# Reordering the first loads of a two-layer encoder trunk: x over two queues, the first weight tile in two transfers, small tensors moved behind later tiles

## The edit

- x: its second half is issued on ScalarE's queue, its first half is SyncE's first transfer; the four small transfers of the norms' gains become two, behind it. The rows of the gains come in another order, and `gain_at` finds their columns.
- The first weight tile comes in two transfers of half the contraction rows each, with a semaphore of its own for the first; `high` waits for each half at units 0 and 2.
- The second weight tile is issued right behind. The rope and lambda inputs and the broadcast gains (`load_start`, `load_rows`) follow it, and the two projection weights of the latents (`load_small`) follow the third tile.
- The router's weights are loaded, and split, in the dense stage.

```diff
@@ -101,6 +101,11 @@
 def rope_freqs():
     f = [1.0 / (np.float32(10000.0) ** (np.arange(0, d, 2, dtype=np.float32) / np.float32(d))) for d in (DA_DIM, ROPE)]
     return np.concatenate(f).astype(np.float32)[None, :]
+
+
+def gain_at(k, c):
+
+    return (k % 2 * DEPTH + k // 2) * KC + c
 
 
 class Place:
@@ -325,6 +330,7 @@
         loaded = [sem(f"weights_loaded{i}") for i in range(MOE_SLOTS)]
         hi_ready, lo_ready, unit_used = sem("hi_ready"), sem("lo_ready"), sem("unit_used")
         x_loaded = [sem(f"x_loaded{t}") for t in range(TOKS)]
+        first_loaded = sem("first_loaded")
         rope_in, lam_in = sem("rope_in"), sem("lam_in")
         gain_loaded = [sem(f"gain_loaded{i}") for i in range(2)]
         small_loaded, router_loaded = sem("small_loaded"), sem("router_loaded")
@@ -409,11 +415,10 @@
                 sp.dma_start(gain[k][:, :], gains_v[k].to_broadcast([P, D])).then_inc(gain_loaded[k], 16)
 
             def load_small(l):
-                if l:
-                    sp.wait_ge(ml_proj, 3)
-                    sp.wait_ge(lat_ready, 1)
                 sp.dma_start(w_uq[:, :, :], mla_w_uq[l].rearrange("(c p) n -> p c n", p=P)).then_inc(small_loaded, 16)
                 sp.dma_start(w_ukv[:, :], mla_w_ukv[l]).then_inc(small_loaded, 16)
+
+            def load_rows(l):
                 sp.dma_start(latent_gain[:, 0:Q_RANK], mla_q_norm[l:l + 1].to_broadcast([P, Q_RANK])).then_inc(small_loaded, 16)
                 sp.dma_start(latent_gain[:, Q_RANK:], mla_kv_norm[l:l + 1].to_broadcast([P, KV_RANK])).then_inc(small_loaded, 16)
                 sp.dma_start(sub_gain[:, :], da_subln[l:l + 1].to_broadcast([P, DA_V])).then_inc(small_loaded, 16)
@@ -424,28 +429,44 @@
                 sp.dma_start(freq[:, :], freqs.to_broadcast([P, FREQS])).then_inc(rope_in, 16)
                 for i, vec in enumerate((lq1, lk1, lq2, lk2)):
                     sp.dma_start(lam_vecs[:, i, :, :], vec.unsqueeze(0).to_broadcast([P, DEPTH, DA_DIM])).then_inc(lam_in, 16)
-                sp.dma_start(r_w[:, :, :], router[0].rearrange("(c p) n -> p c n", p=P)).then_inc(router_loaded, 16)
+
+            def load_first():
+
+                at, cols = IN_TILES[0]
+                dst = raw[0][:, :].rearrange("p (c n) -> p c n", c=KC)[:, :, 0:cols]
+                half = KC // 2
+                sp.dma_start(dst[:, 0:half, :], w_in_v[0, :, 0:half, at:at + cols]).then_inc(first_loaded, 16)
+                sp.dma_start(dst[:, half:KC, :], w_in_v[0, :, half:KC, at:at + cols]).then_inc(loaded[0], 16)
 
             def attention(l):
                 place = Place(UNIT0[l], TILE0[l])
                 for n, (at, cols) in enumerate(IN_TILES):
-                    load(place, n, w_in_v[l, :, :, at:at + cols], cols)
                     if l == 0 and n == 0:
+                        load_first()
+                    else:
+                        load(place, n, w_in_v[l, :, :, at:at + cols], cols)
+                    if l == 0 and n == 1:
                         load_start()
-                    if n == 1:
-                        load_small(l)
+                        load_rows(0)
+                    if l == 0 and n == 2:
+                        load_small(0)
+                    if l == 1 and n == 1:
+                        sp.wait_ge(ml_proj, 3)
+                        sp.wait_ge(lat_ready, 1)
+                        load_small(1)
+                        load_rows(1)
                 for n in range(2):
                     load(place, 4 + n, w_out_v[l, :, :, n * FB:(n + 1) * FB])
 
-            for k in range(2 * DEPTH):
-                sp.dma_start(gain_rows[k * KC:(k + 1) * KC, :],
-                             norms_v[k].rearrange("(c p) -> c p", p=P)).then_inc(gain_rows_loaded, 16)
-            for t in range(TOKS):
-                sp.dma_start(x[:, t, :], x_v[:, t, :]).then_inc(x_loaded[t], 16)
+            sp.dma_start(x[:, 0, :], x_v[:, 0, :]).then_inc(x_loaded[0], 16)
+            for i, norm_w in enumerate((norm_mix, norm_ffn)):
+                sp.dma_start(gain_rows[i * DEPTH * KC:(i + 1) * DEPTH * KC, :],
+                             norm_w.rearrange("l (c p) -> (l c) p", p=P)).then_inc(gain_rows_loaded, 16)
             attention(0)
             place = Place(DENSE_UNIT, DENSE_TILE)
             load(place, 0, gate_v[0, :, :, 0:FB])
             load(place, 1, up_v[0, :, :, 0:FB])
+            sp.dma_start(r_w[:, :, :], router[0].rearrange("(c p) n -> p c n", p=P)).then_inc(router_loaded, 16)
             with sp.Fori(0, DENSE_STEPS - 2) as i:
                 step = Place(DENSE_UNIT + 8, DENSE_TILE + 2, fb=i)
                 load(step, 0, gate_v[0, :, :, bass.ds((i + 1) * FB, FB)])
@@ -546,7 +567,11 @@
             def high(place, units, cols=FB):
 
                 for i in units:
-                    if i % TILE_UNITS == 0:
+                    if place.unit + i == 0:
+                        sc.wait_ge(first_loaded, 16)
+                    elif place.unit + i == 2:
+                        sc.wait_ge(loaded[0], 16)
+                    elif i % TILE_UNITS == 0:
                         sc.wait_ge(loaded[place.slot(i // TILE_UNITS)], place.loaded(i // TILE_UNITS))
                     if place.unit + i >= RING:
                         sc.wait_ge(unit_used, place.used(i - RING))
@@ -585,7 +610,7 @@
                     sc.wait_ge(x_turned, 4 * k + b + 1)
                     for c in range(2 * b, 2 * b + 2):
                         ins = sc.activation(hT_hi[:, c, :], bank[b][:, c % 2 * S:(c % 2 + 1) * S], ACT.Copy,
-                                            scale=gain_cols[:, KC * k + c:KC * k + c + 1])
+                                            scale=gain_cols[:, gain_at(k, c):gain_at(k, c) + 1])
                     ins.then_inc(xT_hi, 1)
 
             def heads_of(b):
@@ -689,6 +714,7 @@
                                   bank[banks[t]][:, 0:chunks * P].rearrange("p (c t) -> p c t", c=chunks),
                                   ACT.Copy).then_inc(aT_hi_ready, 1)
 
+            sc.dma_start(x[:, 1, :], x_v[:, 1, :]).then_inc(x_loaded[1], 16)
             sc.wait_ge(consts, CONSTS)
             root_table()
             sc.wait_ge(gains_ready, 1)
@@ -704,13 +730,13 @@
             sc.activation(sines[:, 1, :, :], angle[:, :, :], ACT.Sin, scale=0.5).then_inc(sines_ready, 1)
             sc.wait_ge(dots, 1)
             sc.activation(lam_exps[:, :, :], lam_dots[:, :, :], ACT.Exp).then_inc(lam_exp, 1)
+            attention(0)
+
+
+            high(Place(DENSE_UNIT, DENSE_TILE), range(AHEAD, 8))
+            silu_of(Place(DENSE_UNIT, DENSE_TILE), 1, TOKS, FB)
             sc.wait_ge(router_loaded, 16)
             sc.activation(r_halves[:, :, 0, :], r_w[:, :, :], ACT.Copy).then_inc(r_split, 1)
-            attention(0)
-
-
-            high(Place(DENSE_UNIT, DENSE_TILE), range(AHEAD, 8))
-            silu_of(Place(DENSE_UNIT, DENSE_TILE), 1, TOKS, FB)
             with sc.Fori(0, DENSE_STEPS - 2) as i:
                 step = Place(DENSE_UNIT + 8, DENSE_TILE + 2, fb=i)
                 high(step, range(0, AHEAD))
@@ -886,7 +912,7 @@
                     ve.wait_ge(xT_hi, 4 * k + b + 1)
                     for c in range(2 * b, 2 * b + 2):
                         ins = ve.scalar_tensor_tensor(out=hT_lo[:, c, :], in0=bank[b][:, c % 2 * S:(c % 2 + 1) * S],
-                                                      scalar=gain_cols[:, KC * k + c:KC * k + c + 1],
+                                                      scalar=gain_cols[:, gain_at(k, c):gain_at(k, c) + 1],
                                                       in1=hT_hi[:, c, :].bitcast(F32), op0=ALU.mult, op1=ALU.subtract)
                     ins.then_inc(xT_lo, 1)
 
@@ -1096,13 +1122,13 @@
                 ins = ve.tensor_tensor(lam_prod[:, i, :, :], lam_vecs[:, 2 * i, :, :], lam_vecs[:, 2 * i + 1, :, :], ALU.mult)
             chain(ins)
             ve.tensor_reduce(lam_dots[:, :, :], lam_prod[:, :, :, :], AX.X, ALU.add).then_inc(dots, 1)
+            attention(0)
+
+
+            low(Place(DENSE_UNIT, DENSE_TILE), range(AHEAD, 8))
+            multiply(Place(DENSE_UNIT, DENSE_TILE).used(7), 1, TOKS, (2, 3), FB)
             ve.wait_ge(r_split, 1)
             ve.tensor_tensor(r_halves[:, :, 1, :], r_w[:, :, :], r_halves[:, :, 0, :].bitcast(F32), ALU.subtract).then_inc(r_split, 1)
-            attention(0)
-
-
-            low(Place(DENSE_UNIT, DENSE_TILE), range(AHEAD, 8))
-            multiply(Place(DENSE_UNIT, DENSE_TILE).used(7), 1, TOKS, (2, 3), FB)
             with ve.Fori(0, DENSE_STEPS - 2) as i:
                 step = Place(DENSE_UNIT + 8, DENSE_TILE + 2, fb=i)
                 low(step, range(0, AHEAD))
@@ -1487,7 +1513,7 @@
                     ins.then_inc(act_turned, 1)
 
             pe.wait_ge(consts, CONSTS)
-            pe.wait_ge(gain_rows_loaded, 16 * 2 * DEPTH)
+            pe.wait_ge(gain_rows_loaded, 16 * 2)
             n = 2 * DEPTH * KC
```

(8 more changed lines are left out.)

## The computation

```python
for l in range(DEPTH):                       # DEPTH = 2
    h = rmsnorm(x, norm_mix[l])
    proj = h @ w_in[l]                       # 1024 x (3 * 512 + 416)
    da_q, da_k, da_v, c_q, c_kv, k_rope = jnp.split(proj, IN_SPLITS, axis=-1)
    # rope on da_q, da_k; differential attention; lam from four small vectors
    q = rmsnorm(c_q, mla_q_norm[l]) @ mla_w_uq[l]
    kv = rmsnorm(c_kv, mla_kv_norm[l]) @ mla_w_ukv[l]
    # rope on part of q and on k_rope; softmax attention
    x = x + jnp.concatenate([o_da, o_ml], axis=-1) @ w_out[l]
    h = rmsnorm(x, norm_ffn[l])
    if l % 2 == 0:
        x = x + swiglu(h, ffn_w_gate[0], ffn_w_up[0], ffn_w_down[0])     # 2816 wide
    else:
        x = x + moe_swiglu(h, moe_router[0], moe_w_gate[0], moe_w_up[0], moe_w_down[0])  # 8 experts, 3584 wide
return rmsnorm(x, norm_final)
```

## Baseline

| | |
|---|---|
| time before, median of 3 | 1457.19 us (1457.02 to 1459.71) |
| profiled execution: its own time | 1457.23 us |
| profiled execution: span | 1455.5 us |
| PE (TensorE matmul) busy | 1404.9 us, 97% of the span |
| DVE (VectorE) busy | 1159.2 us, 80% |
| ACT (ScalarE) busy | 998.9 us, 69% |
| mean granted TensorE clock | 0.987 |
| HBM read | 415.84 MB, 286 GB/s over the span |

### One profiled run, no edit

One profiled execution on the slowest core, in us unless ns is written; L12 is line 12 of the kernel. 1 busy time (PEld: TensorE's weight loads), 2 busy tenths in 40 slices (PEclk: granted clock), 3 DMA queues, 4 the chain that ended last, 5 costly groups with the idle time before them and its releaser, 6 DMA issues.

```text
span 1455.5 us, 19724 instructions
## 1 busy us (share of the span) xinstructions
PE 1404.9 (97%) x6619; PEld 1168.0 (80%) x6619; DVE 1159.2 (80%) x1359; ACT 998.9 (69%) x1270; POOL 1.6 (0%) x13
## 2 busy tenths in 40 slices
PE   6989999999989999999999999999999999999995
PEld 5768788888678888888788888878888888888884
DVE  4885555457676997997999798799989979989995
ACT  4485444354756877887788688778878877878783
POOL 0000000000000000000000000000000000000000
PEclk9999999999988999999999999999999999999998
DMA  7506455373167998998899799889979989998960
GB/s 280 181 9 224 173 175 198 118 249 137 52 231 282 396 370 315 367 378 329 313 398 383 290 379 379 315 329 397 387 284 389 372 311 380 386 362 299 390 234 31
DMA packets 155077, 417.50 MB, mean 287 GB/s; under 512 B 4976, under 2 KB 10896, under 8 KB 147088
## 3 DMA queue, kind: packets, MB, share of 16 engines
q1 hardware_dynamic: 155024, 416.90, 76.6%
HBM read 415.84 MB, written 1.05 MB: 286 GB/s over the span
## 4 chain that ended last, share of the span: by engine, by line
PE 90%; DVE 5%; issue 2%; ACT 2%; DMA 1%; SPq 1%; DVEq 0%; ACTq 0%
PE psum L1284 27%; PE psum L1286 27%; PE psum L1285 27%; PE psum L1556 2%; PE psum L1486 2%; DVE w_lo L851 1%; DMA raw<-in_w_in 1%; PE psum L1448 1%; PE psum L1472 1%; ACT arena L645 0%; DVE x L1206 0%; DVE neg_max L980 0%; PE psum L1369 0%; PE psum L1607 0%; PE psum L1397 0%
## 5 line engine op out<-in xcount | busy, mean ns | idle before, releaser
L851 DVE TENSOR_TENSOR w_lo<-raw,w_hi 128x1024 fp32r<-128x1024 f32 (+2 forms) x454 | 527.6, 1207 | 114.0 <-ACT w_hi L558 110.8
L558 ACT ACTIVATE w_hi<-raw 128x1024 fp32r<-128x1024 f32 (+2 forms) x454 | 462.4, 1048 | 137.2 <-PE psum L1286 126.3
L851 DVE TENSOR_TENSOR w_lo<-arena,w_hi 128x1024 fp32r<-128x1024 f32 x336 | 392.5, 1220 | 28.3 <-ACT w_hi L558 25.4
L558 ACT ACTIVATE w_hi<-arena 128x1024 fp32r<-128x1024 f32 x336 | 345.8, 1059 | 46.1 <-PE psum L1286 43.4
L1284 PE MATMUL psum<-w_hi,g_hi 128*128 128x512 f32 x928 | 367.5, 396 | 3.6 <-DVE w_lo L851 2.6
L1286 PE MATMUL psum<-w_hi,g_lo 128*128 128x512 f32 x928 | 362.0, 390 | 0.0
L1285 PE MATMUL psum<-w_lo,g_hi 128*128 128x512 f32 x928 | 361.4, 389 | 0.0
L1284 PE MATMUL psum<-w_hi,y_hi 128*128 128x512 f32 x568 | 222.0, 391 | 2.5 <-DVE y_lo L1051 2.5
L1286 PE MATMUL psum<-w_hi,y_lo 128*128 128x512 f32 x568 | 221.6, 390 | 0.0
L1285 PE MATMUL psum<-w_lo,y_hi 128*128 128x512 f32 x568 | 221.0, 389 | 0.0
L1284 PEld LDWEIGHTS psum<-w_hi,g_hi 128*128 128x128 f32 x928 | 175.3, 189 | 39.0 <-DVE w_lo L851 3.4
(11 more groups left out here) (192 smaller groups left out, 913.1 us busy)
## 6 DMA issues: line engine op xcount, KB each, us to landing
raw<-in_moe_w_gate SPq DMA_DIRECT2D x28, 2048.0 KB, 9.9
raw<-in_moe_w_up SPq DMA_DIRECT2D x28, 2048.0 KB, 9.9
arena<-in_moe_w_up SPq DMA_DIRECT2D x28, 2048.0 KB, 9.7
arena<-in_moe_w_down SPq DMA_DIRECT2D x28, 2048.0 KB, 9.5
arena<-in_moe_w_gate SPq DMA_DIRECT2D x28, 2048.0 KB, 9.2
raw<-in_moe_w_down SPq DMA_DIRECT2D x28, 2048.0 KB, 9.1
raw<-in_w_in SPq DMA_DIRECT2D x6, 2048.0 KB, 14.6
raw<-in_ffn_w_gate SPq DMA_DIRECT2D x5, 2048.0 KB, 7.9
```

What stands on the lines that cost most here:

```text
L558: sc.activation(dst, src, ACT.Copy).then_inc(hi_ready, 1)
L851: ve.tensor_tensor(lo, src, hi, ALU.subtract).then_inc(lo_ready, 1)
```

## On the chip

About level: a run takes 0.46% less time than it did.

| | before | after |
|---|---|---|
| time, median | 1457.11 us (1455.66 to 1459.71) | 1450.95 us (1449.52 to 1452.05) |
| ratio | | 0.9954, 95% interval 0.9943 to 0.9964 |
| span of the profiled execution | 1455.5 us | 1449.3 us |
| PE busy | 1404.9 us | 1403.6 us |
| mean granted clock of that execution | 0.987 | 0.987 |

The account below looks back on a forecast made before the run. The prediction took TensorE to be starved in the first 45 us by loads and the work behind them. Its gains summed to 8.5 us, with latents perhaps 1 us late against them; it forecast 1449.2 us, range 1445.5 to 1453.5.

Parts of the forecast that it names:

- Time won at the start stays won, as TensorE is busy throughout later: First 45 us: TensorE starved by loads and the work behind them, later busy almost throughout, so time won should stay won.
- The start brings 2.5 us: First projection matmul, at 14.03 us after 4.20 us idle: x issued earlier and half a tile to wait for take 2.5 us off.
- Issued right behind the first, the second tile lands near 17 us, before it is needed, and the gap of 2.4 us goes: Second weight tile, issued at 8.71 us and landing at 25.2: should land near 17 us, removing TensorE's 2.4 us gap.
- The angles and lambdas move ahead with the tile, and the wait of 1.85 us for the third unit goes: Projection: units 4 and 5 ready early, rope and lambda work moves ahead, the 1.85 us wait at 35.31 us for unit 6 goes.
- Without the gap the clock does not drop, worth 1.7 us: Behind the wait at 35.31 us: granted clock 0.79 over 8.10 us; without the gap no drop, worth 1.7 us.
- The latents come 1 us late: After the second tile, about 33 us: rope inputs land behind that tile, so the scaled latents' chain may arrive 1 us late.
- The router's split costs nothing on TensorE's path in the dense stage: Dense stage: the router's split adds under 0.5 us, off TensorE's path.
- The strongest way to be slower, a new wait of 9 us for angles and latents: Small transfers queued with the third tile delay angles and latents: TensorE wait some 9 us, lower clock, 1459 us; slower: 0.02.

## Looking back

### Why the prediction's direction and main reason held, and some of its terms did not

The main cause of the 0.46% is the place of the second weight tile among the loads. Before, it stood behind small transfers, a stretch of 7.5 us at 33 to 173 GB/s; it landed at 25.22 us, and TensorE waited 2.09 us for it and 1.85 us more for its third unit. With the new order of the loads alone the kernel took 1452.35 us against 1457.59 (ratio 0.9966); with everything but that order it took 1454.95 against 1456.55 (ratio 0.9988). The new order also puts the latents' weights behind the third tile; no run separates that from the place of the second tile, and it rests on the traces, where both waits are gone. Forecast was 1449.2 us with a range of 1445.5 to 1453.5, measured 1450.95.

- *Time won at the start stays won, as TensorE is busy throughout later.* Mostly right. The third tile's matmuls came 7.69 us earlier, the transposes behind attention 6.77 us, and the span was 6.2 us shorter. Most of what was lost went in one stretch of half rate among the scores.
- *The start brings 2.5 us.* The first matmul came at 11.97 instead of 14.03 us, 2.06 us. Its worth in time is smaller and not settled: with the start undone the ratio to the kernel before was 0.9965, where the whole change gave 0.9954 and, on another chip, 0.9962, so 0.4 to 1.6 us, with intervals that overlap; the traces show 1.4 us behind the attention. The new start let the last of the latents' weights land at 32.55 or 33.36 us instead of 34.80, and that landing, with VectorE's work behind it, sets when the third tile begins.
- *Issued right behind the first, the second tile lands near 17 us, before it is needed, and the gap of 2.4 us goes.* Right: it landed at 16.2 us, and its first matmul ran at 22.87 us with no wait before it. The matmuls' own wait was 2.09 us, not 2.4. The Trainium skill, "DMA: Bandwidth & Descriptors", section "Bandwidth", has the rule that transfers under 64 KB are dominated by their descriptors. The trace agrees as far as its slices tell: in the kernel before, the positions (1 KB), the frequencies (24 KB), the router's weights (32 KB) and four lambda vectors of 64 KB each, which is the rule's bound, landed between 11.4 and 19.9 us, and the slices from 10.5 to 18 us moved 33 to 173 GB/s between stretches near 400.
- *The angles and lambdas move ahead with the tile, and the wait of 1.85 us for the third unit goes.* Right: no such wait is left in the kernel after.
- *Without the gap the clock does not drop, worth 1.7 us.* Through the projection it held, but as a gain of its own the term was counted too high. With TensorE quicker there before, it would have met the latents, which VectorE finished at 40.70 + 1.41 = 42.11 us, 0.43 us ahead of their transposes at 42.54; so by these rows the clock alone could give some 0.4 us in the kernel before (an estimate). And a half-rate stretch came in the scores at 70 us, where two score groups took 1.15 and 1.09 us instead of 0.70, 0.84 us more together. In another execution of the same kernel it did not come. One profile of the kernel before cannot tell whether its wait of 1.85 us brought on its own half-rate stretch.
- *The latents come 1 us late.* Right in kind: TensorE waited 0.54 us for them in one profile and 1.49 us in another, since the last of their weights landed at 32.55 and 33.36 us; in the first of the two, VectorE was done with its work ahead of them only then, too.
- *The router's split costs nothing on TensorE's path in the dense stage.* No cost shows. Moving the router's load and split alone left the time at 1456.51 against 1456.55 us. Put back into the whole change they raised the ratio from 0.9954 or 0.9962 to 0.9976, 2 to 3 us, with intervals that touch or overlap. With the new order but the old start, the last of the latents' weights landed at 34.82 us with the router's load ahead of it and at 34.80 without, and the ratios were 0.9966 and 0.9965: there the move was worth nothing.
- *The strongest way to be slower, a new wait of 9 us for angles and latents.* It named the right place, but the wait was 0.54 to 1.49 us.

The prediction's sum and its forecast do not quite meet: the terms make 8.5 us, 7.5 with the 1 us against them, while 1449.2 us lies 8.0 us below the 1457.19 us measured before. The traces show 7.7 us at the third tile and 6.2 us at the end, so the time came within 1.8 us partly because errors of both signs met. Counted too high were the start (2.5 for 2.06 us), the gap (2.4 for 2.09) and the clock; not counted was the first tile's own time, 0.67 us shorter in this pair of profiles. Some 0.6 us were lost in many small places after the attention, which no row names.

### What to carry to other kernels

Count, for every load that a busy engine will wait for, what stands ahead of it in its queue, by the GB/s of the slices and not by bytes: here some 300 KB of broadcasts and scattered pieces stood in a stretch of 7.5 us, in which the 400 GB/s seen around it would have moved 3 MB (an estimate). Put such loads behind the last tile that is needed soon, and check which small load then becomes the next limit. Mend the order first: alone it gave 0.34%, where the quicker start and the router's move without it gave 0.12%. And try small steps together as well as one by one: with the new order, neither of those two gave anything alone, and the traces show 1.4 us for both.

### What the hardware showed that was not expected

TensorE's half-rate stretches (1.2 instead of 2.4 GHz) fell at different places in different profiles. Beside the slow first matmuls, the profiles show one at 36 us in the kernel before (behind a wait of 1.85 us), one at 25.7 us in the kernel with the old order of loads (behind 4.34 us), one at 36 us with the router's load put back (behind 2.52 us), one at 78 us with only the router's load moved (behind 0.38 us), and one at 70 us in the kernel after, where the waits just before were 0.40, 0.85 and 0.27 us. A second profile of the kernel after, with waits of 0.40, 0.86 and 0.28 us there, has none. The times follow, roughly: over 45 executions of the kernel before on two chips, time and mean granted clock have a correlation of -0.76. The median was 1455.90 us at 0.989, 1455.67 at 0.987, 1457.40 at 0.986 and 1458.64 at 0.985. The Trainium skill, "TensorE: Matmul & The Clock Gate", section "Part 1: The HAM clock gate", says that what monitors TensorE runs freely and does not restart with the kernel; the two profiles of one kernel fit that. For effects of 0.1% this spread, not the trace, sets what a time can tell.

The mean granted clock also leaves something out. In the kernel before, it reads 1.00 for 14 to 19 us, though the first matmuls, 416 columns wide, started 0.35 us apart there and 0.19 us apart afterwards; with only the router's load moved, matmuls at the same 0.35 us have a granted clock of 0.50 beside them. The distance between starts shows a slow stretch that the clock's record misses.
